# Norm factors from row squares, own keys last, and logits between K's k-steps in a sparse-attention layer

## What was changed

- Keys are laid out per core with zeros first and the core's own 128 rows last; Q and the indexer's query then read `xh` and `xl` at the last 128 columns, and a separate own copy is only copied from there later.
- The eight 512 KB row blocks of x are loaded as well, behind x. ACT squares each with a sum along the row; `sqsum`, the sixteen small matmuls and the separate own and halo sums go.
- The norm's product (`rbc`) goes ahead of the last k-step of K's first half. The indexer's keys are no longer multiplied by `rbc`; the score is, once.
- The logits are issued 3, 3 and 2 at a time, between a unit of Q and k-steps of K's second half. The rest of Q comes behind four of these k-steps, not ahead of them.
- POOL takes over ACT's rounding of V's four units and of K (`KH`), and its first units wait for the indexer's rotation. The tables are loaded in two parts, and `xg` late.
- `hT` is made at the end of the search (`X`), ahead of the mask's steps, no longer behind them; V's last two tiles come in steps 28 and 29.

```diff
-K_UNITS = (0, 1, 6, 7)
+K_UNITS = (0, 1, 2, 6)
-Q_UNITS = tuple(range(2, 6))
+Q_UNITS = (3, 4, 5, 7)
-TASKS = {2: ["Q"], 6: ["H11"], 13: ["R4", "R5"], 14: ["R6", "R7"], 16: ["V0", "B"], 18: ["V1"], 20: ["V2"], 23: ["V3"],
-         25: ["K0"], 26: ["K1"], 27: ["V4"], 28: ["K2", "V5"], 29: ["K3"],
-         30: ["H20"], 32: ["V6", "V7"]}
+TASKS = {2: ["P"], 9: ["R4", "R5"], 10: ["R6", "R7", "Q"], 12: ["V0"], 13: ["V1"], 15: ["V2"], 17: ["V3"], 18: ["B"],
+         19: ["V4"], 22: ["V5"], 28: ["V6"], 29: ["V7"], 30: ["H20"], 32: ["X"]}
...
+                for t in range(TILES):
+                    sp.dma_start(rows[t][:], t_in["x_rows"][t * P:(t + 1) * P, :]).then_inc(row_loaded[t], 16)
...
+            split_unit(2)
+
+            pool.wait_ge(S["ki_rope"], 3)
+            for n in range(3, V_UNITS[0]):
                 split_unit(n)
+            for n in V_UNITS:
+                pool.wait_ge(*unit_arrived(n))
+                g.tensor_scalar(unit_hi(n), unit_raw(n), 1.0, None, ALU.mult).then_inc(S["v_w_hi"], 1)
+                split_unit(n)
             rotate_k()
             for b in range(PAIRS):
-                rest_of_k(b)
+                split_k(b)
...
                 if k == KB - 1:
 
-                    pe.wait_ge(S["sq_step"], KB - 1)
                     pe.wait_ge(S["consts_ready"], 1)
-                    for t in range(TILES):
-                        i = mm(pb[7][:, 2 * t:2 * t + 2], sqsum[:, t * P:(t + 1) * P], ones[:, 0:2], start=True, stop=True)
-                    i.then_inc(S["sums_psum"], 1)
+                    pe.wait_ge(S["diag_ready"], 1)
+                    for n, b in enumerate((2, 7)):
+                        mm(pb[b], ones[:], diag[:, 4 * n:4 * n + 4, :].rearrange("p t s -> p (t s)"), start=True, stop=True).then_inc(S["rbc_psum"], 1)
...
-            for j, (h, n) in enumerate(LOGITS):
-                if j >= 3:
-                    pe.wait_ge(S["relu_ready"], j - 2)
...
+            for j in range(3):
+                logits(j)
+            pe.wait_ge(S["rbc_ready"], 2)
+            own_unit(Q_BLOCK, 0, 7)
+            for j in range(3, 6):
+                logits(j)
             k_second(2)
+            for j in range(6, len(LOGITS)):
+                logits(j)
+            k_second(3)
+            for j in range(1, 4):
+                own_unit(Q_BLOCK, j, 7)
+            for k in range(4, KB):
+                k_second(k)
...
-                    if k >= 3:
-                        act.wait_ge(S["sq_step"], max(k - 3, 1))
-                    A(squares[k % 3], xraw[:, k, :], ACT.Square).then_inc(S["squares"], 1)
...
+            for t in range(TILES):
+                act.wait_ge(row_loaded[t], 16)
+                A(rows[t][:], rows[t][:], ACT.Square, accum_out=ssT[:, t:t + 1]).then_inc(S["row_squares"], 1)
...
-            V.scalar_tensor_tensor(key[:], key[:], 0.0, adm[:], ALU.add, ALU.min).then_inc(KEY_STEP, 1)
+            V.scalar_tensor_tensor(key[:], key[:], 0.0, rbc[:], ALU.add, ALU.mult).then_inc(KEY_STEP, 1)
             dve.wait_ge(KEY_STEP, 9)
+            V.tensor_tensor(key[:], key[:], adm[:], ALU.min).then_inc(KEY_STEP, 1)
```

More of the change, by code:

```diff
@@ L73 @@
 RING = 5
+PLACES = (0, 1, 2, 3, 4, 0, 1, 3, 2, 4, 0, 3)
 FIRST_TAIL = CONV_UNITS[-1] + 1
-CONV_PLACES = (2, 3, 4, 0)
-TAIL_PLACES = (6, 1, 5, 2, 3, 4, 0)
+CONV_PLACES = (1, 2, 4, 0)
+TAIL_PLACES = (6, 3, 5, 1, 2, 4, 0)
 FIRST = 2 * P
@@ L84, in steps @@
     return [(name, *(int(n) for n in word[len(name):].split(".") if n)) for name, word in names]
-SP_STEPS = steps("""w13 w20 w14 w15 w16 w17 w18 w19 w21 w22 w23 w24 w25 w26 w27 w28 w29 w30 w31 w32 w33 w34 w35 w36 w37 xr w38 w39""")
+SP_STEPS = steps("""w20 w14 w15 w16 w17 w18 w19 w21 w22 w23 w24 w25 w26 w27 w28 w29 w30 w31 w32 w33 w34 w35 w36 w37 xr w38 w39""")
 PE_STEPS = steps("""W1.0 W1.1 W1.2 W1.3 W2.0 W2.1 W2.2 W2.3 S0 W3.0 S1 W3.1 S2 T0 W3.2 W3.3 S3 T1 O0 W4.0 S4 W4.1 O1 W4.2 T2 W4.3 S5
@@ L100 @@
 h31 t2 g2 h32 tc e4 t3 g3 h33 h34 e5 o2 t4 g4 h35 o3 h36 h37 t5 g5 e6 o4 h38 t6 g6 e7 o5 t7 g7 h39 o6 o7""")
-DVE_STEPS = steps("""hx u m0 m1 m2 p0 ga r0 r1 m3 p1 o0 r2 r3 o1 m4 p2 gz m5 p3 r4 r5 o2 p4 o3 gb m6 p5 yq
+DVE_STEPS = steps("""u m0 m1 m2 p0 ga r0 r1 m3 p1 o0 r2 r3 o1 m4 p2 gz m5 p3 r4 r5 o2 p4 o3 gb m6 p5 yq
 r6 m7 o4 p6 o5 r7 p7 o6 o7""")
@@ L150, in build @@
         Kf, _, _ = place("Kf", [P, PAIRS, SEQ], F32, o_KL)
-        sq, _, e = place("sq", [P, 2, SEQ], F32, o_KL)
+        rows = [place(f"rows{t}", [P, DM], F32, (o_KH if t < 4 else o_KL) + 4 * DM * (t % 4))[0] for t in range(TILES)]
         diag, _, _ = place("diag", [P, TILES, P], F32, o_KL)
-        sqsum, _, e = place("sqsum", [P, SEQ], F32, e)
-        xrow, _, e = place("xrow", [P, DM], F32, e)
         VP, o_V, _ = place("VP", [P, TILES, HEADS, 2, HD], F32R)
@@ L199, in build @@
         stdT, rstd = small("stdT", TILES), small("rstd", TILES)
-        ss, std, rstd_own = small("ss", 2), small("std", 2), small("rstd_own", 2)
+        ssT = small("ssT", TILES)
+        own = rstd[:, TILES - 1:TILES]
         half_rstd, half_rstd2, halo_rstd2 = small("half_rstd", 1), small("half_rstd2", 1), small("halo_rstd2", 1)
@@ L271, in build @@
         S = {n: sem(n) for n in names}
+        row_loaded = [sem(f"row_loaded{t}") for t in range(TILES)]
+        first_loaded = sem("first_loaded")
         x_loaded = [sem(f"x_loaded{k}") for k in range(KB)]
@@ L331, in unit_is_hi @@
         def unit_is_hi(n):
-            return S["w_hi"], sum(1 for m in range(n + 1) if m not in CONV_UNITS)
+            if n in V_UNITS:
+                return S["v_w_hi"], n - V_UNITS[0] + 1
+            return S["w_hi"], sum(1 for m in range(n + 1) if m not in CONV_UNITS + V_UNITS)
         def unit_is_split(n):
@@ L362, in _ @@
                 sp.dma_start(x_first[:, HALF:SEQ], t_in["xT"][0][:, HALF:SEQ]).then_inc(x_first_loaded[1], 16)
-                load_unit(0)
-                for k in (1, 2, 3):
-                    load_x(k)
+                sp.dma_start(wraw[:, 0, 0:FIRST], t_in["units"][0][:, 0:FIRST]).then_inc(first_loaded, 16)
+                load_x(1)
+                sp.dma_start(wraw[:, 0, FIRST:], t_in["units"][0][:, FIRST:]).then_inc(unit_loaded[0], 16)
+                load_x(2)
+                load_x(3)
                 sp.dma_start(kiraw[:, 4:8, :], t_in["w_ki"][:, 4:8, :]).then_inc(ki_w_loaded[1], 16)
@@ L369, in _ @@
                     load_x(k)
-                sp.dma_start(xg[:], t_in["own_T"]).then_inc(S["xo_loaded"], 16)
+                for t in range(TILES):
+                    sp.dma_start(rows[t][:], t_in["x_rows"][t * P:(t + 1) * P, :]).then_inc(row_loaded[t], 16)
                 for a in range(2):
                     sp.dma_start(iqraw[:, 4 * a:4 * a + 4, :], t_in["w_iq"][:, 4 * a:4 * a + 4, :]).then_inc(iq_w_loaded[a], 16)
[L373 to L381, removed]
+                load_unit(2)
+                for a, table in enumerate((rotC, rotS)):
+                    sp.dma_start(table[0:ROT, :], t_in["rot"][a][0:ROT, :]).then_inc(S["ki_tables_loaded"], 16)
+                load_unit(3)
+                sp.dma_start(cosq[:], t_in["rot_own"][0]).then_inc(S["rope_loaded"], 16)
+                sp.dma_start(sinq[:], t_in["rot_own"][1]).then_inc(S["rope_loaded"], 16)
+                load_unit(4)
                 load_unit(5)
+                sp.wait_ge(S["ki_sum"], 2)
+                sp.dma_start(ks[0:RH, :], kk[RH:ROT, :]).then_inc(S["ki_swapped"], 16)
+                sp.dma_start(ks[RH:ROT, :], kk[0:RH, :]).then_inc(S["ki_swapped"], 16)
                 load_unit(6)
@@ L405, in scatter_k @@
                         sp.dma_start(Kf[to:to + ROT, b, :], rotG[of:of + ROT, :]).then_inc(k_back[b], 16)
-                for n in range(7, 11):
-                    load_unit(n)
                 gather_k(0)
                 gather_k(1)
-                load_unit(11)
-                load_unit(12)
+                load_unit(7)
+                for a, table in enumerate((rotC, rotS)):
+                    sp.dma_start(table[ROT:P, :], t_in["rot"][a][ROT:P, :]).then_inc(S["tables_loaded"], 16)
+                for n in V_UNITS:
+                    load_unit(n)
+                sp.dma_start(xg[:], t_in["own_T"]).then_inc(S["xg_loaded"], 16)
+                sp.dma_start(taps[:], t_in["taps"]).then_inc(S["taps_loaded"], 16)
+                sp.wait_ge(S["x_lo"], KB + 2)
+                for a, x in enumerate((xh, xl)):
+                    sp.dma_start(xo[:, a, :, :].bitcast(F32), x[:, :, SEQ - P:SEQ].bitcast(F32)).then_inc(S["xo_loaded"], 16)
                 gather_k(2)
                 gather_k(3)
+                load_unit(12)
+                load_unit(13)
                 for b in range(PAIRS):
@@ L462, in rotate_k, with split_k @@
                 g.tensor_tensor(rotG[:], rotG[:], rotX[:], ALU.add).then_inc(S["k_rope"], 1)
-            def rest_of_k(b):
+            def split_k(b):
+                if b == 0:
+                    for back in k_back:
+                        pool.wait_ge(back, 32)
```

(125 more changed lines are left out.)

107 lines of the change are left out of this document (36 added, 71 removed).

## What the kernel has to compute

```python
xn = rms_norm(x, norm_pre_g)                    # x: (1, 1024, 1024) f32
proj = einsum("bsd,dp->bsp", xn, w_in)          # h, b, c, z_conv, q, k, v, z_attn, q_idx, k_idx, w_idx
y_conv = b_gate * conv3_causal(c_gate * h) * silu(z_conv)
q, k, q_idx, k_idx = rope_partial(...)          # first quarter of each head
score[t, s] = sum_h w_idx[t, h] * relu(q_idx[t, h] . k_idx[s] / 8) / 2
sel = the 256 best admissible keys of each query (admissible: not beyond its chunk of 64)
o = softmax attention of 8 heads x 64 over sel
y_attn = o * silu(z_attn)
out = x + rms_norm(concat([y_conv, y_attn]) @ w_out, norm_post_g)
```

## The kernel as it stood

| what | before |
|---|---|
| time, median of 3 runs | 230.12 us (230.06 to 230.6) |
| the profiled execution | 229.26 us |
| its span, slowest core | 227.4 us (cores 220.9 to 227.4) |
| busy PE, DVE, ACT, POOL | 204.1, 160.2, 131.0, 110.1 us |
| chain that ended last, by engine | PE 26%, DVE 24%, ACT 17%, DMA 12%, issue 9%, SPq 7% |
| TensorE's largest waits | 4.4 us for `Pr`, 3.3 us issue, 2.8 us for `sqsum` |

### Profiler output for the unedited kernel

How to read it: one execution, slowest core, us unless ns; L and a number is a source line. 1 busy time by engine, 2 the same in 40 slices (tenths; PEclk the granted TensorE clock), 3 DMA queues, 4 the chain that set the end, 5 groups by cost and what they waited for, 6 DMA issues and landing times.

```text
span 227.4 us, 2821 instructions; the slowest of 8 cores (220.9 to 227.4 us)
## 1 busy us (share of the span) xinstructions
PE 204.1 (90%) x958; PEld 163.4 (72%) x958; DVE 160.2 (70%) x340; ACT 131.0 (58%) x212; POOL 110.1 (48%) x56
## 2 busy tenths in 40 slices
PE   6499996899999999999999999769759999997990
PEld 6278884878864788888888889756457788775970
DVE  0469999946977998889799695993224665768425
ACT  3599967226067625754575797201595869766431
POOL 1114579504521690400091496040999998974300
PEclk9769999569999999999999999996958999999996
DMA  4999996003681020202304699407924364573002
GB/s 96 302 339 304 309 323 229 0 0 106 254 262 40 0 92 3 92 0 42 52 3 66 174 305 299 176 0 195 336 115 144 138 187 175 182 272 108 0 0 92
DMA packets 10466, 33.06 MB, mean 145 GB/s; under 512 B 1986, under 2 KB 2242, under 8 KB 10452
## 3 DMA queue, kind: packets, MB, share of 16 engines
q1 hardware_dynamic: 10308, 32.63, 45.7%
q10 hardware_dynamic: 144, 0.26, 0.3%
HBM read 30.72 MB, written 0.52 MB: 137 GB/s over the span
## 4 chain that ended last, share of the span: by engine, by line
PE 26%; DVE 24%; ACT 17%; DMA 12%; issue 9%; SPq 7%; POOL 3%; DVEq 0%; ACTq 0%; POOLq 0%
DMA wraw<-units 6%; PE banks L496 5%; PE banks L498 5%; PE banks L497 5%; ACT junk_high L855 4%; DMA xraw<-xT 3%; DVE sqsum L965 3%; PE banks L698 3%; PE banks L711 3%; ACT junk_low L855 2%; ACT xh L773 2%; SPq L405 2%; DVE Kf L1005 2%; DVE ge L1101 2%; PE banks L518 2%
## 5 line engine op out<-in xcount | busy, mean ns | idle before, releaser
L444 POOL TENSOR_TENSOR wlo<-wraw,whi 128x1024 fp32r<-128x1024 f32 x25 | 65.0, 2612 | 58.0 <-ACT whi L743 58.0
L743 ACT ACTIVATE whi<-wraw 128x1024 fp32r<-128x1024 f32 x25 | 26.2, 1055 | 12.6 <-DMA wraw<-units 12.6
L496 PE MATMUL banks<-xh,whi 128*128 128x512 f32 x64 | 27.2, 425 | 0.6 <-DVE wlo L955 0.6
L498 PE MATMUL banks<-xh,wlo 128*128 128x512 f32 x64 | 26.6, 416 | 0.0
L497 PE MATMUL banks<-xl,whi 128*128 128x512 f32 x64 | 26.6, 416 | 0.0
L496 PE MATMUL banks<-whi,xh 128*128 128x512 f32 x64 | 25.0, 390 | 0.0
L498 PE MATMUL banks<-whi,xl 128*128 128x512 f32 x64 | 24.9, 389 | 0.0
L497 PE MATMUL banks<-wlo,xh 128*128 128x512 f32 x64 | 24.9, 389 | 0.0
L855 ACT ACTIVATE junk_high<-key,cand 128x512 bf16<-128x512 int16 x16 | 11.6, 722 | 16.0 <-DVE cand L1103 10.3
L1155 DVE CUSTOM_DVE_ANT_0 Pr<-banks,bias 128x1024 f32<-128x1024 f32 x8 | 9.8, 1224 | 14.7 <-PE banks L698 9.8
L444 POOL TENSOR_TENSOR more_lo<-more_raw,more_hi 128x1024 fp32r<-128x1024 f32 x6 | 14.3, 2389 | 8.6 <-ACT more_hi L743 8.6
(11 more groups left out here) (216 smaller groups left out, 495.9 us busy)
## 6 DMA issues: line engine op xcount, KB each, us to landing
wraw<-units SPq DMA_DIRECT2D x30, 512.0 KB, 7.3
xraw<-xT SPq DMA_DIRECT2D x7, 512.0 KB, 11.7
more_raw<-units SPq DMA_DIRECT2D x6, 512.0 KB, 5.0
whi_raw<-units SPq DMA_DIRECT2D x4, 512.0 KB, 10.3
iqraw<-w_iq SPq DMA_DIRECT2D x2, 520.0 KB, 17.9
adm<-admit SPq DMA_DIRECT2D x2, 512.0 KB, 4.3
xg<-own_T SPq DMA_DIRECT2D x1, 520.0 KB, 15.4
x_first<-xT SPq DMA_DIRECT2D x2, 256.0 KB, 4.4
```

The costliest lines, as they stand in the source:

```text
L444: g.tensor_tensor(unit_lo(n), unit_raw(n), unit_hi(n).bitcast(F32), ALU.subtract).then_inc(S["w_lo"], 1)
L496: mm(acc, lh, rh, start=first, stop=False)
L498: return mm(acc, ll, rh, start=False, stop=last)
L743: A(unit_hi(n), unit_raw(n), ACT.Copy).then_inc(S["w_hi"], 1)
```

## Timing with the edit

The edit cost 5.6% of the run time.

The kernel became slower: 242.92 us (241.86 to 243.3, 4 runs) against 230.09 us (229.44 to 230.6, 4 runs), a ratio of 1.056 with a 95% interval of 1.051 to 1.061. The profiled execution's slowest core has a span of 241.4 us (the eight cores: 234.2 to 241.4), where it was 227.4.

The account below looks back on a forecast made before the run. The prediction took TensorE's way through K's first half as the bound: 6.5 + 3.0 = 9.5 us to gain, 8 us left after waiting and slow clock. 230.1 - 8 = 222 us, range 215 to 228.

Parts of the forecast that it names:

- TensorE gains about 8 us in K's first half: TensorE in K's first half, 37.5 to 52.0 us: 9.5 us to gain, less 1 us waiting and some slow clock, leaves 8.
- The row blocks land at about 35 us and the norm product starts at about 38: Ahead of the norm product: about 9.7 MB moved by about 35 us, then square (0.95 us), root, reciprocal, diagonal; product about 38.
- The same gain reaches the other path: the search gains about 10 us: Logits from 67.4 to near 55 us, DVE's work ahead being shorter; spread logits and an added score pass leave about 10 us.
- V's last tiles hold the search's steps, so the mask gains what V gains: V's last tiles hold search steps 28 and 29; the mask, at 151.8 us, gains what V gains, and the end follows.
- POOL's added rounding may take some of it back: POOL's added rounding and the late first units may hold V up and take back some gain; no size given.
- the way to 233 us: Row blocks late, TensorE idle and slow, POOL holding V, K and the convolution's input, `hT` waiting: 233 us; slower 0.13.

## Looking back

### Why the prediction was wrong

I forecast 222 us, a range of 215 to 228 and a faster kernel with a chance of 0.82. It took 242.92 us.

- *TensorE gains about 8 us in K's first half.* This held, a little smaller: 6 us. The slow clock of 0.63 is gone; the indexer's query begins at 46.0 us on the slowest core, where it began at 52.2.
- *The row blocks land at about 35 us and the norm product starts at about 38.* The last landed at 37.4 and the product started at 40.6; TensorE waited 2 us at the full clock. My sum put the last landing 2 us early; behind it the last square, the root and the diagonal took 3 us, as reckoned.
- *The same gain reaches the other path: the search gains about 10 us.* This is the first step that failed. The search began 1.5 us later (84.2 against 82.7, the median over the eight cores). I took it that DVE's work ahead of the logits gets shorter because there is less of it. But the change also lets POOL start its subtractions at the moment at which DVE splits the indexer's keys. DVE's two operations took 4.56 us instead of 1.28; TensorE stood for 4.5 us, and its granted clock was then 0.50 for 16 us on the slowest core. With POOL's start moved behind those two operations and nothing else changed, the search began 6.7 us earlier than with the change as it stands and the kernel took 236.18 us. Even then the search had gained 5.2 us on the kernel before, not 10: the logits began 10 us earlier than before the change, but spread between k-steps they took 11.6 us instead of 7.1. The Trainium skill, page "SBUF — State Buffer", section "Who interferes with whom", says that a VectorE instruction with two inputs in SBUF and a GpSimd instruction that reads SBUF exclude each other, and that the second waits for the whole of the first; the 4.56 against 1.28 us agree. The kernel before already had such rows: beside POOL's subtractions, an exclusive-or took 3.30 us, where the same operation took 1.22 on the slowest core of the kernel after, where POOL was idle when it began.
- *V's last tiles hold the search's steps, so the mask gains what V gains.* The link was right and the sign was wrong. V ended 10 us later, not earlier, and the search waited for it: 9.2 to 10.4 us on the eight cores in the waits for V's tiles, and 1.6 to 4.6 us for `hT`, which waits for the convolution, which waits for `xg` behind K's work on POOL. From the search's beginning to the mask it took 79.7 us instead of 69.7. With only the order of the search put back it took 74.6 and the kernel 237.0 us, with V as late as the change had made it; with only `xg` moved ahead of K's work on POOL, 238.27 us.
- *POOL's added rounding may take some of it back.* I named POOL, V, K, the convolution's input and `hT` ahead of the mask as the way to 233 us, and gave slower 0.13. Half of that way came about: TensorE's clock stayed up at the norm product, but POOL did hold V and the convolution's input, and `hT` and the mask waited. I had put nothing in the sum for it, because I never laid POOL's added work end to end; and the meeting of POOL and DVE ahead of the logits was on neither side. On POOL, one rounding takes 2.8 us and one subtraction 2.4: four units of V make 21 us, four blocks of K again 21 us, and `xg` is behind both.

The main cause, then, is where the change puts POOL's work and what it makes wait for it. With three edits that move no work between engines (POOL's start behind the splitting of the keys, `xg` ahead of K's work, the order of the search as before) the kernel takes 231.24 us, 1.0052 times the time before (0.9993 to 1.011), so 11.7 of the 12.8 us are back. Alone, the three gave 6.7, 4.7 and 5.9 us, so what they remove overlaps. The 5 us by which the search then begins earlier than before the change are not in the time: from its beginning to the mask it takes 73.8 us against 69.7, and a wait for `kd`, from which the search's second half starts, came with the order put back and is 4.7 us longer. The rounding's being on POOL isn't the cause by itself: put back on ACT for V alone, it let V end 8 us earlier and made the kernel some 3 us slower (246.87 us, 1.071 times the time before against 1.056), because the convolution then waited 12.7 us for `xg`. With `xg` ahead of K's work the same step gained 1.8 us, and what it would gain beside all three edits no run shows.

### What to carry to other kernels

Where a change moves work to an engine that is idle, write its work down end to end with measured durations, and look at who waits for the last item: here the last item was a 1.9 us multiplication behind 40 us of other work. An order that is tuned to one schedule (V's tiles in fixed steps of a search) turns every delay of its input into a wait of the main loop; when inputs move, the steps must move with them. A single edit can have the wrong sign where two queues end together: V's rounding on ACT cost some 3 us with `xg` late and gained 1.8 us with `xg` early. And where one engine's start is tied to a semaphore, ask which operations of another engine run in the microsecond behind it.

### What the runs showed of the hardware

- POOL's multiplication by 1.0 with one input took 2.77 us for 128x1024 elements, more than its subtraction with two (2.39); ACT's copy of the same size took 1.06.
- How long TensorE's clock stays down after a wait differs from core to core in one run. In the 20.5 us after 57 us of the kernel after, with waits of 4.0 to 6.8 us on all cores, the mean granted clock was 0.58 and 0.59 on two cores and 0.75 to 0.83 on six; these two were among the three longest spans (241.4 and 239.9 us). The longest wait, 6.8 us, was not on one of them (0.75). In the run with POOL's start moved, the clock was 1.00 in the same stretch on the six cores that had waited 0.5 to 0.8 us, and 0.92 and 0.67 on the two that had waited 1.7 and 2.6.
- DVE operations met by POOL's subtractions took longer: two subtractions of 64x512 took 4.56 us instead of 1.28, a scan of 128x1024 4.33 instead of 2.29, the step that makes `mE` from `mC`, of that size, 2.93 instead of 1.28.
